# Fused attention stage: key low part on both partition halves, second score pass with the full 128-row stationary operand

### What is the reference?

```python
s = jnp.einsum('bnqkgd,bnjkd->bnkgqj', qb, kb).astype(jnp.float32) * (HEAD_DIM ** -0.5)
...
s = s + bias
...
m = jnp.maximum(jnp.max(s, axis=-1, keepdims=True), sink_l)
p = jnp.exp(s - m)
denom = jnp.sum(p, axis=-1, keepdims=True) + jnp.exp(sink_l - m)
o = jnp.einsum('bnkgqj,bnjkd->bnqkgd', (p / denom).astype(v.dtype), vb)
```

### Which lines change?

`k_lo` gets 128 partitions in place of 64; GpSimd computes the low part of the key on both halves; the second score matmul takes all 128 rows of `q_split`, so that it also adds query low times key low.

```diff
-        k_hi, k_lo = sb("k_hi", [2 * DH, NKV, BAND], F32R), sb("k_lo", [DH, NKV, BAND], F32R)
+        k_hi, k_lo = (sb(n, [2 * DH, NKV, BAND], F32R) for n in ("k_hi", "k_lo"))
...
-                pool.tensor_tensor(k_lo[:, kv, cols], k_raw[:DH, kv, cols], k_hi[:DH, kv, cols].bitcast(F32), ALU.subtract).then_inc(k_lo_done, 1)
+                pool.tensor_tensor(k_lo[:, kv, cols], k_raw[:, kv, cols], k_hi[:, kv, cols].bitcast(F32), ALU.subtract).then_inc(k_lo_done, 1)
...
-                    pe.matmul(out, q_split[:DH, head], k_lo[:, kv, keys], start=False, stop=True).then_inc(s_mm, 1)
+                    pe.matmul(out, q_split[:, head], k_lo[:, kv, keys], start=False, stop=True).then_inc(s_mm, 1)
```

### What did one profiled run look like?

How to read it: one execution, slowest core, us unless ns; L and a number is a source line. 1 busy time by engine, 2 the same in 40 slices (tenths; PEclk the granted TensorE clock), 3 DMA queues, 4 the chain that set the end, 5 groups by cost and what they waited for, 6 DMA issues and landing times. The chain is left out here.

```text
span 3259.3 us, 41227 instructions
## 1 busy us (share of the span) xinstructions
PE 2871.8 (88%) x15039; PEld 2459.2 (75%) x15039; DVE 1438.8 (44%) x2698; ACT 1193.3 (37%) x2059; POOL 370.4 (11%) x406
## 2 busy tenths in 40 slices
PE   7999868578888888845999999999999999999990
PEld 5888767445565555534999999999999999999980
DVE  3221166344444444456454444544444444544334
ACT  3221144334344443411433443433434344334324
POOL 0000000011111111110101111111111111011100
PEclk9999989779899989966999999999999999999995
DMA  5121232332332222232445544454544444455428
GB/s 164 70 96 71 66 118 81 105 88 87 91 97 79 88 79 86 67 121 72 155 138 164 166 140 141 158 167 136 154 154 152 151 148 156 138 162 167 144 76 291
DMA packets 229019, 406.08 MB, mean 125 GB/s; under 512 B 11435, under 2 KB 75724, under 8 KB 228940
## 3 DMA queue, kind: packets, MB, share of 16 engines
q1 hardware_dynamic: 204460, 340.05, 30.7%
q0 software_dynamic: 24480, 65.02, 8.5%
HBM read 322.20 MB, written 82.83 MB: 124 GB/s over the span
## 5 line engine op out<-in xcount | busy, mean ns | idle before, releaser
L1128 DVE TENSOR_TENSOR we_lo<-we_raw,we_hi 128x1024 fp32r<-128x1024 f32 x384 | 467.1, 1224 | 603.8 <-ACT we_hi L1123 603.2
L106 PE MATMUL p_psum<-p_xT_hi,we_hi 128*128 128x384 f32 x2048 | 693.0, 338 | 0.0
L108 PE MATMUL p_psum<-p_xT_hi,we_lo 128*128 128x384 f32 x2048 | 685.3, 335 | 0.0
L107 PE MATMUL p_psum<-p_xT_lo,we_hi 128*128 128x384 f32 x2048 | 685.0, 334 | 0.0
L1123 ACT ACTIVATE we_hi<-we_raw 128x1024 fp32r<-128x1024 f32 x384 | 401.2, 1057 | 7.7 <-DMA we_raw<-w_gate 7.5
L107 PEld LDWEIGHTS p_psum<-p_xT_lo,we_hi 128*128 128x128 f32 x2048 | 384.7, 188 | 0.6
L106 PEld LDWEIGHTS p_psum<-p_xT_hi,we_hi 128*128 128x128 f32 x2048 | 384.4, 188 | 0.6
L108 PEld LDWEIGHTS p_psum<-p_xT_hi,we_lo 128*128 128x128 f32 x2048 | 384.4, 188 | 0.0
L106 PE MATMUL p_psum<-we_hi,p_hid_hi 128*128 128x512 f32 x768 | 300.2, 391 | 0.0
L108 PE MATMUL p_psum<-we_hi,p_hid_lo 128*128 128x512 f32 x768 | 299.0, 389 | 0.0
L107 PE MATMUL p_psum<-we_lo,p_hid_hi 128*128 128x512 f32 x768 | 298.8, 389 | 0.0
(11 more groups left out here) (216 smaller groups left out, 4316.7 us busy)
## 6 DMA issues: line engine op xcount, KB each, us to landing
we_raw<-w_gate SPq DMA_DIRECT2D x32, 2048.0 KB, 7.7
we_raw<-w_up SPq DMA_DIRECT2D x32, 2048.0 KB, 7.9
we_raw<-w_down SPq DMA_DIRECT2D x32, 2048.0 KB, 8.6
zT<-p_z SPq DMA_DIRECT2D x54, 256.0 KB, 2.0
p_x<-x POOLq DMA_DIRECT2D x6, 2048.0 KB, 8.1
p_q_raw<-zT SPq DMA_DIRECT2D x96, 128.0 KB
p_wo_raw<-x SPq DMA_DIRECT2D x24, 512.0 KB, 7.6
h<-p_wo_raw SPq DMA_DIRECT2D x24, 512.0 KB, 6.9
```

Of the source, the lines that this page charges most:

```text
L106: pe.matmul(out, lhi, rhi, start=first, stop=False)
L107: pe.matmul(out, lhi, rlo, start=False, stop=False)
L108: return pe.matmul(out, llo, rhi, start=False, stop=last)
L1128: dve.tensor_tensor(self.lo[:, n % self.HL, ks], self.raw[:, n % self.RAW, ks], self.hi[:, n % self.HL, ks].bitcast(F32), ALU.subtract).th ...
```

### How fast was the old version?

| what | value |
|---|---|
| median of 3 runs | 3253.2 us (3247.04 to 3254.98) |
| profiled execution, its own time | 3260.93 us |
| profiled execution, span | 3259.3 us |
| TensorE busy over the span | 2871.8 us (88%) |
| VectorE, ScalarE, GpSimd busy | 1438.8, 1193.3, 370.4 us |
| window 1000 to 1200 us (mixer): TensorE busy | 168.59 us, granted clock 0.93 |
| the same window: VectorE, ScalarE, GpSimd busy | 93.53, 84.15, 35.35 us |

### What happened to the run time?

New time over old: 0.9832, so faster.

The changed kernel takes 3196.97 us (median of 4 runs, 3195.72 to 3203.85) against 3254.09 us before (median of 4 runs), 57.1 us less; the ratio is 0.9832 with a 95% interval of 0.981 to 0.9853. The profiled execution took 3196.31 us, with a span of 3194.6 us.

What follows compares the result with a forecast made beforehand. TensorE's program was taken to set the mixer's pace. 96 groups times 0.7 us gave 67 us, less about 5 us for first units and edge tiles: 62 us off 3253 us, so 3191 us, range 3178 to 3216.

Steps and rivals of the forecast that it cites:

- an idle time of 0.18 us ahead of the 64-row load: Mixer score passes: the load of another height was read as not overlapping the matmul ahead, entering and leaving the 64-row pass.
- a group of two heads: Mixer scores: four matmuls of 384 columns take 1.46 or 1.37 us, about 0.72 with one height, saving 0.65 to 0.74.
- the saving lies on the path: Transposes behind the scores release ScalarE, then VectorE, up to TensorE's 2.75 us wait before value products; all moves forward.
- TensorE's waits don't grow: Mixer: the 2.75 us wait before the value products shouldn't grow, as its chain moves forward with the transposes.
- GpSimd's subtraction: Key's low part in the mixer: covers more partitions of the same length and has slack.
- The sum, 62 us: Whole mixer: 96 groups times 0.7 us is 67 us, about 5 us less for first units and edge tiles.
- the first units and the narrower edge tiles: Mixer: about 5 us less saved, because first units wait for transfers and edge tiles are narrower.
- The way to a slower kernel: Mixer clock falls from 0.93 to 0.80, stretching busy time about 104 us, less 62 saved: 3295 us; chance of slower 0.03.

### Why was the prediction right, and where its sum missed?

The main cause of the measured 57.1 us is the alternation of 128-row and 64-row passes on TensorE. In the kernel before, the weight load behind each change of row count came late (the loader stood idle 0.18 us or more ahead of it), so score matmuls of 384 columns started 0.37 us apart; with 128 rows throughout they start 0.18 us apart. The prediction read this from an idle time of 0.18 us ahead of the 64-row load, and three runs bear it out. Another operand of 128 rows in the second pass keeps the gain (3195.37 us). The wider key tile with the 64-row pass kept gains nothing (3252.66 us). And the old passes ordered 128, 128, 64, 64 gain 23.2 us (3230.73 us), with two changes in a group instead of four.

The Trainium skill says in "TensorEngine Tiling (Array Packing)", section "Key Properties", that changing the tiling mode, and not merely the tile, drains TensorE. The traces agree: at the full clock the load typically stood idle 0.18 to 0.29 us at a change of row count, in both directions, and two 64-row passes in a row overlapped.

Point by point:

- The prediction let a group of two heads fall from about 1.4 to 0.72 us and priced it at 0.70 us: the changed kernel's trace has 0.71 us for a group at the full clock. Over eleven middle tiles, with stretches at the lower clock in them, the score matmuls save 0.62 us a group. With TensorE's waits filled by useless matmuls in both kernels, so that the clock stood at 1.00, a group was worth 0.76 us: 0.67 us in the scores, as priced, and some 0.09 us in the matmul right behind the group, which the prediction hadn't counted.
- The prediction said that the saving lies on the path and TensorE's waits don't grow. In the eleven tiles they held: 53.7 us before and 54.1 us after, since the engines that TensorE waits for are themselves released by the transposes right behind the scores. At the start of the stage they didn't: over the whole stage the waits grew from 111.4 to 116.1 us in the profiled executions, 3.4 us of it in the first tile.
- It said that GpSimd's subtraction costs nothing more on 128 partitions: its median stayed at 1.52 us.
- The sum, 62 us, missed by 5 us (57.1 us measured), and the step that failed is its last. The prediction priced the groups at 67 us by rows at the full clock, took 5 us off for the first units and the narrower edge tiles, and took nothing off for the clock. The growth of the waits at the start, 4.7 us, is of the size of that allowance; what went beyond it was the clock. In the eleven tiles it fell from 0.93 to 0.89, the scores gave up only 27.2 us, and the dense and value products, whose code is unchanged, took 5.8 us more; the eleven tiles together saved 22.3 us there, and 33.5 us with the clock held at 1.00. With the waits filled the two kernels differed by 68.8 us, 0.72 us a group over all 96.
- The way to a slower kernel that the prediction named, a clock falling from 0.93 to 0.80, is the right mechanism at a much smaller size than its 104 us. The filled kernels differ by 11.7 us more than the unfilled ones (68.8 less 57.1). The waits grew by 4.7 us unfilled and by 1.4 us filled, so an estimate from these leaves some 8 us to the clock.

That the total came as near as it did is in part luck: the matmul behind each group gave some 6 us more over 96 groups than the price had (0.76 against 0.70 us), and the clock, which the sum left out, took some 8 us.

How the lower clock comes about is shown only so far: the filled runs put matmuls into TensorE's two waits of a tile, 2.1 and 2.75 us, and changed nothing else, and the low stretches of the middle tiles went away. Why the changed kernel, with the same waits, has more of them in its middle tiles isn't settled.

### What carries over to other kernels?

Where short matmuls of different row counts alternate on TensorE, look at the starts and at the idle time ahead of the weight loads, not at the lengths: each change of height cost about 0.19 us here, as much as the 0.18 us from one 384-column matmul to the next. Fill the operand up to the full height if the extra product is harmless or wanted, or else put passes of one height next to each other. And when a saving shortens the work between waits that stay, read the granted clock of the stretch before counting the full sum.

### What did the runs show of the hardware?

TensorE's clock was worth more than expected. In the kernel before, 19 useless matmuls for each tile from the fourth on, put into waits that stayed, brought the clock of the middle tiles to 1.00 (2.4 GHz) and took 29 us off (3251.62 to 3222.86 us); in the changed kernel they took off 43 us (3196.97 us, from the earlier runs, to 3154.02 us). Twelve value products took 2.80 us behind a filled wait and 4.49 us behind an unfilled one of the changed kernel:

```profile
1009.94 4.49 PE L1023 MATMUL p_psum<-p_pt,p_v 128*64 128x512 f32 x12 [2.76 <-issue]
```

The Trainium skill tells in "TensorE: Matmul & The Clock Gate", section "HAM oscillation — how this bites in real kernels", of a kernel in which a wait of TensorE in every round lets the clock fall each time. The traces agree in part: mean granted clocks of 0.93 and 0.89 with the waits, and 1.00 with the waits filled, in a stage where TensorE of the kernel before was busy 84% of the time (168.59 of 200 us). But the clock didn't fall as much in each round: the eleven tiles of the kernel before have the same waits, and their clocks lie between 0.82 and 0.99.
